# Expert rows gathered into eight buffers in turn instead of eleven

## The chip, the cores and the metric

One NeuronCore of a Trainium2 chip runs the whole program in one launch. The metric is the device time of an execution in microseconds (us); the time of a kernel is the median of its runs.

## The reference, cut to what matters

Two trunk layers are run on 384 tokens (128 context tokens and 256 latent tokens) of width 1024, in float32. Each layer ends in an expert layer (PEER): every token picks 16 of 16384 experts in each of 8 heads, and each expert is one row of `u` and one of `v`.

```python
e = (jnp.take_along_axis(i1, ci // PEER_TOPK, axis=-1) * N_KEYS
     + jnp.take_along_axis(i2, ci % PEER_TOPK, axis=-1))
g = jax.nn.softmax(sc, axis=-1)
act = jax.nn.gelu(jnp.einsum('thkd,td->thk', u[e], hb).astype(jnp.float32), approximate=False) * g
return jnp.einsum('thk,thkd->td', act.astype(hb.dtype), v[e])
```

So 384 x 128 = 49152 rows of 8 KB (1024 floats of `u`, then 1024 of `v`) are fetched by index in each layer.

## The kernel before

The tokens are three tiles of 128. In `experts()`, each tile takes 128 gathers (`SLOTS`). One gather is an indirect DMA issued by POOL (L2007): 128 indices, one for each partition, so 128 rows of 8 KB, 1.05 MB, land in one row buffer. Four gathers make a batch (`BATCH`), so a tile has 32 batches and a layer 96, numbered 0 to 95 here, and 384 gathers, numbered 0 to 383. The gathers of a layer run through its three tiles without a break.

For each batch the engines work in this order. VectorE takes a dot of each landed row's `u` half with the token's activations (L2420, one per gather), ScalarE puts the four dots through Gelu (L2095), VectorE spreads the results into a small matrix `Z` (L2432), and TensorE multiplies the `v` halves by it (L2228, eight matmuls, each recorded in two passes) and adds them up in two PSUM banks. The last matmul of a batch raises the semaphore `v_done` by one. Before the dots of a batch, TensorE lays the activations out over the partitions (L2150) and ScalarE copies them to SBUF (L2051). Between the batches of a tile, VectorE also does the routing of the next tile in pieces (top-16 searches, L2262 to L2311, and the choice of the indices, L2287 to L2340), as `expert_order()` hands them out; TensorE and ScalarE do the queries and scores for it. The third tile has no routing to do. At the end of a tile VectorE adds the sum to the residual (L2443, L2450).

Which row buffer a gather lands in is written out by hand in the list `ROW_OF`, one entry per gather of a layer. There are 14 buffers (`ROWS`), 0 to 9 and `ROW_C` (10), `ROW_G` (11), `ROW_E` (12), `ROW_S` (13). Buffers 2 to 9 lie in the ring of weights, which is free in this phase; the others lie on regions that the layer uses for something else at its start or its end. POOL issues the gathers in order. Ahead of each it waits for `v_done` to reach the batch of the gather that had the same buffer last (`use_before`), so that the rows there have been used. With the eleven buffers of the repeating part, gather n waits for the batch of gather n - 11; so the release by one batch lets four gathers go, of which three belong to one batch and one to the batch ahead of it.

SP, apart from this, loads the first weights of the next layer after 95 of the 96 batches (`load_ahead`), into the place of buffers 2 to 9, so the last four gathers of a layer use buffers elsewhere. Then a barrier of all engines ends the layer.

Of the kernel before, what the change touches and what calls it, by code (L numbers as in the profile page):

```python
# [25 lines left out]
T = 3  # L26
# [11 lines left out]
SLOTS = PH * TOPK  # L38
# [351 lines left out]
ROW_C, ROW_G, ROW_E, ROW_S = 10, 11, 12, 13  # L390
ROWS = 14
G_BATCHES = 11

ROW_OF = [0, 1, ROW_E, ROW_S, 2, 3, 4, 5, ROW_C, ROW_G] * 2 + [0, 1, ROW_E, ROW_S]
ROW_OF += [2, 3, 4, 5, ROW_C, ROW_G, 0, 1, ROW_S, 2, 3, 4]
ROW_OF += [5, ROW_C, ROW_G, 0, 1, 6, 7, 2, 3, 4, 5, ROW_C]
while len(ROW_OF) < T * SLOTS:
    ROW_OF += [0, 1, 6, 7, 2, 3, 8, 9, 4, 5, ROW_C]
ROW_OF = ROW_OF[:T * SLOTS - 10] + [9, ROW_C, 4, 5, 6, 7, 0, 1, ROW_E, ROW_C]


def last_batch(k, tiles=T):

    return max(n for n in range(tiles * SLOTS) if ROW_OF[n] == k) // BATCH

# [2198 lines left out]
```

How the kernel before makes its waits and increments, by code:

```python
    def load_weights(self, sp, l, upto):  # L564
        io = self.io
        while self.loaded < min(upto, len(self.chunks)):
            n = self.loaded
            kind, i = self.chunks[n]
            if n == self.extra:
                self.loaded += 1
                continue
            r = self.turn(n)
            if r >= RING:
                old = next(i for i in range(n) if i != self.extra and self.turn(i) == r - RING)
                sp.wait_ge(self.S["psum_full"], self.G.number(self.last[self.chunks[old]]) + 1)
            src, width = {
                "big": (io["w_big"], CHUNK), "again": (io["w_big"], CHUNK), "small": (io["w_small"], KD * 64),
                "uq": (io["w_uq"], KQ * 512), "ukv": (io["w_ukv"], 2048)}[kind]
            s = self.place(self.chunks[n])
            src = src[bass.ds(l, 1), i].rearrange("a p n -> p (a n)")
            sp.dma_start(self.arena[:, s:s + width], src).then_inc(self.S[f"weights_landed{r % RING}"], 16)
            self.loaded += 1
# [14 lines left out]
    def wait_weights(self, pe, chunk):  # L598
        n = self.chunks.index(chunk)
        if self.layer and n < AHEAD:
            pe.wait_ge(self.ahead[n], 16)
            return
        if n == self.extra:
            pe.wait_ge(self.S["extra_weights_landed"], 16)
        else:
            r = self.turn(n)
            ahead = len(range(r % RING, AHEAD, RING)) if self.layer else 0
            pe.wait_ge(self.S[f"weights_landed{r % RING}"], 16 * (r // RING + 1 - ahead))
```

## Time and profile before

| | us |
|---|---|
| median of 3 runs | 3520.26 |
| lowest and highest of them | 3517.33, 3525.12 |
| the profiled execution's span | 3522.7 |
| TensorE busy | 2721.0 |
| VectorE busy | 2085.1 |
| POOL busy | 978.9 |
| ScalarE busy | 829.0 |

The profiled execution's own time is its span, from the first to the last instruction; it lies within the three times. The page's busy times are for the whole span, in which stages of different kinds follow one another; the DMA rate by slices shows which of them move the expert rows. In the traces an idle time is put down to what ended it. A time to landing runs from the start of POOL's issue to the moment at which the whole gather is there.

### The profile page before, as it was taken

The numbers are of one execution on the slowest core, as the hardware profiler recorded it, in microseconds if no ns is written. First come the engines' busy times: TensorE is split into PE (matmuls) and PEld (weight loads), VectorE is DVE, ScalarE is ACT, GpSimd is POOL, SyncE is SP. The second block draws the span as 40 slices with busy tenths as digits, with TensorE's granted clock in tenths as the row PEclk, the third lists the DMA queues.
The fourth block names the chain that finished last, engine by engine and source line by source line (L and its number), as shares of the span: only waits on it lengthen the run. The fifth ranks groups of instructions, "written<-read, shape, count | busy, mean of one in ns | idle before, by whom it ended". The sixth has DMA issues, their size and how long they took to land. (4 is left out here: it accounts for less than half of the span.)

```text
span 3522.7 us, 41764 instructions
## 1 busy us (share of the span) xinstructions
PE 2721.0 (77%) x15518; PEld 1227.8 (35%) x15518; DVE 2085.1 (59%) x4857; ACT 829.0 (24%) x1940; POOL 978.9 (28%) x868
## 2 busy tenths in 40 slices
PE   7999899998656556656589999999986565566654
PEld 4555655565211101111055556555642111011110
DVE  4975641167696776555469566311766957765554
ACT  1126740032222111111111266300322221111111
POOL 0000410013445444444200004000244454444442
PEclk8999999998766665565699999999986676666656
DMA  5231542349999999999942315323599999999997
GB/s 221 101 112 67 200 166 110 138 160 414 420 417 420 421 417 416 418 421 421 399 164 99 113 72 217 143 96 133 227 420 420 411 420 421 416 417 416 421 421 301
DMA packets 135067, 1022.30 MB, mean 290 GB/s; under 512 B 15296, under 2 KB 17024, under 8 KB 25292
## 3 DMA queue, kind: packets, MB, share of 16 engines
q0 software_dynamic: 110592, 805.36, 55.3%
q1 hardware_dynamic: 20400, 201.50, 14.9%
q10 hardware_dynamic: 3872, 12.78, 1.0%
q8 instruction: 123, 2.02, 0.2%
q14 instruction: 80, 0.66, 0.1%
HBM read 1015.48 MB, written 4.10 MB: 289 GB/s over the span
## 5 line engine op out<-in xcount | busy, mean ns | idle before, releaser
L2420 DVE CUSTOM_DVE_ANT_0 arena<-arena 128x1024 f32<-128x1024 f32 x768 | 927.7, 1224 | 568.0 <-DMA arena<-in_experts_dram,arena 564.6
L2007 POOL DMA_INDIRECT arena<-in_experts_dram,arena x768 | 871.0, 1134 | 1216.3 <-PE bank L2228 879.2
L2228 PE MATMUL bank<-arena 128*32 128x512 f32 x3072 | 645.7, 987 | 703.4 <-DVE arena L2432 703.4
L2051 ACT COPY arena<-bank 128x512 f32<-128x512 f32 x544 | 298.1, 593 | 951.0 <-PE bank L2150 911.8
L2228 PEld LDWEIGHTS bank<-arena 128*32 128x32 f32 x3072 | 109.7, 151 | 1129.5 <-DVE arena L2432 879.3
L2150 PE MATMUL bank<-hn,consts 32*32 32x512 f32 x2240 | 319.4, 738 | 0.0
L899 DVE SCALAR_TENSOR_TENSOR arena<-arena,vec 128x399 f32<-128x399 f32 (+1 forms) x576 | 315.3, 624 | 0.0
L1003 PE MATMUL bank<-hT,arena 128*128 128x384 f32 x896 | 295.1, 493 | 10.0 <-PEq L662 10.0
L1684 PE MATMUL bank<-hT,arena 128*128 128x384 f32 x768 | 256.1, 487 | 0.0
L1003 PEld LDWEIGHTS bank<-hT,arena 128*128 128x128 f32 x896 | 172.5, 193 | 130.5 <-issue 15.0
L1847 DVE TENSOR_TENSOR arena<-bank,arena 128x384 f32<-128x384 f32 x32 | 17.8, 557 | 299.9 <-PE bank L1684 299.9
L1684 PEld LDWEIGHTS bank<-hT,arena 128*128 128x128 f32 x768 | 146.1, 191 | 102.9 <-issue 3.5
L1684 PE MATMUL bank<-arena 128*128 128x384 f32 x512 | 170.4, 486 | 0.0
L2150 PEld LDWEIGHTS bank<-hn,consts 32*32 32x32 f32 x2240 | 62.0, 124 | 308.1 <-issue 306.4
L2095 ACT ACTIVATE arena<-arena 128x4 f32<-128x4 f32 x192 | 39.6, 206 | 536.3 <-DVE arena L2420 536.2
L2150 PE MATMUL bank<-arena,consts 32*32 32x512 f32 x2112 | 154.2, 711 | 0.7 <-DVE arena L2373 0.7
L994 PE MATMUL bank<-arena,hT 128*128 128x512 f32 (+1 forms) x384 | 134.9, 513 | 0.0
L808 POOL TENSOR_TENSOR hn<-hn 2x512 f32<-2x512 f32 x4 | 5.0, 1257 | 442.7 <-DMA hn<-in_mod_rows_dram 437.4
L1980 POOL MEMSET arena<- 128x480 f32 x2 | 1.0, 498 | 454.6 <-POOLq L1872 454.6
L2203 PE MATMUL bank<-hT,arena 128*128 128x256 f32 x512 | 124.8, 402 | 0.0
L1684 PEld LDWEIGHTS bank<-arena 128*128 128x128 f32 x512 | 97.3, 190 | 67.8
L2203 PEld LDWEIGHTS bank<-hT,arena 128*128 128x128 f32 x512 | 100.9, 201 | 36.8 <-issue 20.9
(273 smaller groups left out, 2829.0 us busy)
## 6 DMA issues: line engine op xcount, KB each, us to landing
arena<-in_w_big_dram SPq DMA_DIRECT2D x84, 2048.0 KB, 8.8
arena<-sums_scratch ACTq DMA_DIRECT2D x24, 512.0 KB, 4.7
arena<-in_experts_dram,arena POOLq DMA_INDIRECT x768, 15.3
arena<-mod_scratch SPq DMA_DIRECT2D x8, 1024.0 KB, 12.9
arena<-in_w_uq_dram SPq DMA_DIRECT2D x6, 768.0 KB, 4.6
arena<-in_w_ukv_dram SPq DMA_DIRECT2D x2, 1024.0 KB, 4.8
arena<-in_h0T_dram SPq DMA_DIRECT2D x2, 1024.0 KB, 5.6
out_new_state_dram<-arena SPq DMA_DIRECT2D x8, 256.0 KB, 3.2
```

The lines of the kernel that those rows point to most:

```text
L899: ins = nc.vector.scalar_tensor_tensor(out=o, in0=i, scalar=w, in1=o, op0=ALU.mult, op1=ALU.add)
L994: mm = nc.tensor.matmul(K.bank(name)[:, 0:width], K.hT[:, k, t * P:(t + 1) * P], w[:, k, :], start=k == 0, stop=k == KD - 1)
L1003: mm = nc.tensor.matmul(K.bank(name)[:, 0:TOK], w[:, k, m * P:(m + 1) * P], K.hT[:, k, :], start=k == 0, stop=k == KD - 1)
L1684: mm = K.nc.tensor.matmul(K.bank(name)[:, 0:TOK], w[:, k, m * P:(m + 1) * P], src[:, k, :], start=k == 0, stop=k == KD - 1)
L1847: K.took(nc.vector.tensor_tensor(tmp[:, i % 2, 0:TOK], b, gs[:, i % 2, :], ALU.mult), name)
L2007: nc.gpsimd.indirect_dma_start(row(k), None, io["experts"], bass.IndirectOffsetOnAxis(ap=ei[:, t % 2, column(t, n):column(t, n) + 1], axis ...
L2051: K.took(nc.scalar.copy(spread_h[:, SPREAD_PLACES[place], c * 512:(c + 1) * 512], K.bank(name)[:, :]), name)
L2095: nc.scalar.activation(gel[:, j % 2, :], dots[:, j % 2, :], ACT.Gelu).then_inc(S["gelu_done"], 1)
L2150: mm = nc.tensor.matmul(K.bank(("spread", t, u, c))[32 * g:32 * g + 32, :], K.ident[rows, tok:tok + 1].to_broadcast([32, 32]), K.h2(t)[row ...
L2203: mm = nc.tensor.matmul(K.bank(("pq", m))[:, 0:2 * P], wt[:, k, (m % 4) * P:(m % 4 + 1) * P], K.hT[:, k, P:TOK], start=k == 0, stop=k == K ...
L2228: mm = nc.tensor.matmul(K.ps[ACC[c]][32 * a:32 * a + 32, :], Z[:, j % 2, a, 28 - 4 * r:60 - 4 * r], rw[:, D + c * 512:D + (c + 1) * 512], ...
L2420: nc.vector.tensor_tensor_reduce(out=U_rows, in0=U_rows, in1=spread_h[:, SPREAD_PLACES[spread_places()[n_use][0]], :], scale=1.0, scalar=0 ...
```

## The change

From a layer's 48th gather on, the repeating part of `ROW_OF` has eight buffers (0, 1, 6, 7, 2, 3, 8, 9) in place of eleven; buffers 4, 5 and `ROW_C` leave it. As the first eight of the eleven are the same, the first gather that gets another buffer is number 56. In the repeating part gather n then waits for the batch of gather n - 8, so all four gathers of a batch wait for one and the same batch, two before theirs. The last eight gathers of a layer, in place of the last ten, have buffers of their own order: 4 and 5, which nothing has used since gathers 45 and 46, then 6 and 7, then `ROW_E`, `ROW_C`, 0 and 1.

```diff
 while len(ROW_OF) < T * SLOTS:
-    ROW_OF += [0, 1, 6, 7, 2, 3, 8, 9, 4, 5, ROW_C]
-ROW_OF = ROW_OF[:T * SLOTS - 10] + [9, ROW_C, 4, 5, 6, 7, 0, 1, ROW_E, ROW_C]
+    ROW_OF += [0, 1, 6, 7, 2, 3, 8, 9]
+ROW_OF = ROW_OF[:T * SLOTS - 8] + [4, 5, 6, 7, ROW_E, ROW_C, 0, 1]
```

## Rows read from the trace of the kernel before

**Rows 1.** The page's span, and GB/s in the span's 40 equal slices.

```profile
span 3522.7 us, 41764 instructions
...
GB/s 221 101 112 67 200 166 110 138 160 414 420 417 420 421 417 416 418 421 421 399 164 99 113 72 217 143 96 133 227 420 420 411 420 421 416 417 416 421 421 301
```

**Rows 2.** The page's costliest groups: busy and mean ns, idle before and its releaser.

```profile
L2420 DVE CUSTOM_DVE_ANT_0 arena<-arena 128x1024 f32<-128x1024 f32 x768 | 927.7, 1224 | 568.0 <-DMA arena<-in_experts_dram,arena 564.6
...
L2007 POOL DMA_INDIRECT arena<-in_experts_dram,arena x768 | 871.0, 1134 | 1216.3 <-PE bank L2228 879.2
```

**Rows 3.** Busy time (count) of PE, PEld, DVE, ACT, POOL; clock, DMA share, GB/s.

```profile
1500.00:1600.00 100.00, 60.19 (x320) 10.74 (x320) 50.69 (x91) 13.17 (x29) 42.45 (x40) 0.62 1.01 421
...
2700.00:2800.00 100.00, 58.59 (x444) 11.11 (x448) 90.44 (x278) 21.61 (x48) 44.30 (x38) 0.61 1.00 413
```

**Rows 4.** Timeline of a quiet batch, layer 0: start us, us, what, idle before.

```profile
1562.02 1.22 DVE L2420 CUSTOM_DVE_ANT_0 arena<-arena 128x1024 f32<-128x1024 f32 x1 [1.25 <-DMA arena<-in_experts_dram,arena]
...
1563.76 3.64 PE L2228 MATMUL bank<-arena 128*32 128x512 f32 x16 [4.10 <-DVE arena L2432]
...
1567.70 1.33 POOL L2007 DMA_INDIRECT arena<-in_experts_dram,arena  x1 [4.88 <-PE bank L2228]
...
1571.97 1.22 DVE L2420 CUSTOM_DVE_ANT_0 arena<-arena 128x1024 f32<-128x1024 f32 x1 [1.24 <-DMA arena<-in_experts_dram,arena]
```

**Rows 5.** Source view, line L2007: each layer's first gather, layer 1, then layer 0.

```profile
L2007 POOL DMA_INDIRECT arena<-in_experts_dram,arena x1: 982/982/982, 2513.4 to 2513.4; - x1
...
DMA to landing us min/median/max: 5.6/5.6/5.6
...
L2007 POOL DMA_INDIRECT arena<-in_experts_dram,arena x1: 1112/1112/1112, 766.4 to 766.4; - x1
...
DMA to landing us min/median/max: 5.9/5.9/5.9
```

**Rows 6.** Timeline of POOL's issues: start us, us, what, idle before.

```profile
982.87 1.09 POOL L2007 DMA_INDIRECT arena<-in_experts_dram,arena  x1 [7.08 <-PE bank L2228]
...
1007.69 1.92 POOL L2007 DMA_INDIRECT arena<-in_experts_dram,arena  x1 [10.15 <-PE bank L2228]
...
3174.92 1.27 POOL L2007 DMA_INDIRECT arena<-in_experts_dram,arena  x1 [3.71 <-PE bank L2228]
...
3196.60 1.96 POOL L2007 DMA_INDIRECT arena<-in_experts_dram,arena  x1 [6.02 <-PE bank L2228]
```

**Rows 7.** Source view, L2007: time to landing of the gather issued at 982.87.

```profile
DMA to landing us min/median/max: 12.4/12.4/12.4
```

**Rows 8.** Source view, L2007: time to landing of the gather issued at 3174.92.

```profile
DMA to landing us min/median/max: 14.1/14.1/14.1
```

**Rows 9.** Windows of 1 us, layer 1's first gather, columns of rows 3.

```profile
2515.00:2516.00 1.00, 0.51 (x5) 0.32 (x3) 1.00 (x2) 0.45 (x1) 0.69 (x2) 1.00 1.08 205
...
2516.00:2517.00 1.00, 0.82 (x7) 0.82 (x8) 0.96 (x3) 0.13 (x1) 0.90 (x1) 1.00 0.89 377
...
2517.00:2518.00 1.00, 1.00 (x12) 1.00 (x11) 0.96 (x2) 0.62 (x2) 0.79 (x1) 1.00 1.03 434
```

**Rows 10.** Source view, L2007, 1500 to 1700: duration ns min/median/max.

```profile
L2007 POOL DMA_INDIRECT arena<-in_experts_dram,arena x79: 933/937/1903, 1500.0 to 1698.7; - x79
```

**Rows 11.** DMA queues, 764 to 1682.25: packets, MB, share of 16 engines.

```profile
q0 software_dynamic: 51659, 376.25, 98.9%
```

**Rows 12.** DMA queues, 1500 to 1700.

```profile
q8 instruction: 5, 0.08, 0.2%
...
q14 instruction: 5, 0.04, 0.1%
```

**Rows 13.** Timeline of VectorE, three dots of late tile 2 in layer 0.

```profile
1599.31 1.22 DVE L2420 CUSTOM_DVE_ANT_0 arena<-arena 128x1024 f32<-128x1024 f32 x1 [1.26 <-DMA arena<-in_experts_dram,arena]
...
1602.77 1.23 DVE L2420 CUSTOM_DVE_ANT_0 arena<-arena 128x1024 f32<-128x1024 f32 x1 [2.23 <-DMA arena<-in_experts_dram,arena]
...
1682.28 1.22 DVE L2420 CUSTOM_DVE_ANT_0 arena<-arena 128x1024 f32<-128x1024 f32 x1 [1.26 <-DMA arena<-in_experts_dram,arena]
```

## The prediction, made before the changed kernel was built

> **What bounds the kernel now.** I read the page first: the row of GB/s by slices has two plateaus near 420, about ten of the 40 slices each; those are the two gather phases, one per layer, and nothing else in the kernel comes near that rate [rows 1]. The costliest groups come next: the 768 dots on VectorE (L2420) wait 564.6 us for gathers, and the gathers on POOL (L2007) wait 879.2 us for TensorE's release [rows 2]. Which of the two is the bound is decided by the stretches: in 1500 to 1600 and in 2700 to 2800 alike the DMA engines' share is 1.00 or 1.01, at 413 and 421 GB/s, though VectorE is busy 51% in one and 90% in the other [rows 3]. So the transfers bound the phase, and POOL's wait costs nothing as long as they never run dry.
>
> The ring's turn is read in a quiet batch, number 76 of layer 0 (a layer has 96 batches of four gathers). Its last row lands at 1562.02, when the dot that waited for it starts; the eight TensorE matmuls begin at 1563.76 and take 3.64 us; POOL issues the gathers that this released from 1567.70 on, the first taking 1.33 us; the last row of batch 77 lands at 1571.97 [rows 4]. Three numbers come out. A batch lands every 9.95 us, so a gather takes 2.487 us. Release stands R = 1567.70 - 1562.02 = 5.68 us behind the landing. And the first issue costs p = 1.33 us.
>
> **What the change does to this.** With eleven buffers in turn, the release by batch k lets gathers 4k+11 to 4k+14 go; seven gathers (4k+4 to 4k+10) are then already issued. With eight it lets 4k+8 to 4k+11 go, and only four are ahead. Each gather from the 56th on (numbers 48 to 55 keep their buffers) loses three gathers of lead, 7.46 us. No instruction is added or removed: 768 gathers, dots and releases stay, and POOL, VectorE, TensorE and SP keep their order. All of the cost or gain is in whether the DMA engines run dry.
>
> **The price of a late release.** A transfer stream without gaps wants gather 4k+8 to land five gathers after 4k+3, at 5 x 2.487 = 12.43 us. How soon can it land? The nearest rows are each layer's first gather, which finds the gather queue empty: 5.6 us from an issue of 0.98 us, 5.9 us from one of 1.11 us [rows 5]. That is 4.62 and 4.79 us behind POOL's end; I take 4.70. So no time is lost while R + p stays at or under 12.43 - 4.70 = 7.73. The quiet batch has 5.68 + 1.33 = 7.01: it keeps a margin of 0.72 us, where eleven buffers gave it 8.2.
>
> By the Trainium skill, page "DMA: Bandwidth & Descriptors", section "Anatomy of one DMA — SWDGE (gpsimd) path", one such transfer costs about 2.0 us and its bytes at 436 GB/s; for 1.05 MB that is an estimate of 4.4 us where the trace has 4.62 and 4.79. With it each of the twelve stalls below would be 0.3 us shorter, 29.9 us in all instead of 33.5.
>
> I went through batches 12 to 91 of both layers, those that release a gather with a new distance (later ones release the last eight, which get two or more buffers that have long been free). Landing is the issue's start and its time to landing, or the start of a dot that waited; where nobody waited I add 2.487 us per gather to the last one known. Of the 160 batches 132 stay under 7.73, most by about 0.7; 28 do not. The first is batch 18 of layer 0 (landed about 975.23, issue at 982.87 for 1.09 us, so 8.73, an excess of 1.00), the last is batch 64 of layer 1 (landed 3174.92 + 14.1 = 3189.02, issue at 3196.60 for 1.96 us, so 9.54 and 1.81), and the worst is batch 20 of layer 0 (landed 982.87 + 12.4 = 995.27, issue at 1007.69 for 1.92, so 14.34 and 6.61) [rows 6 to 8]. They are late because VectorE still does routing work for the next tile, or a tile's end, when the rows land; eleven buffers hide that, eight don't.
>
> The excesses don't add up within a run of late batches. Where batch 20 lets the stream slip by 6.61 us, everything behind it lands 6.61 us later while VectorE works on, so the next batches' lateness against the stream is smaller by as much. A run costs its worst batch. Runs and their worst, layer 0: batch 18 1.00, 20 to 29 6.61, 32 1.82, 45 3.50, 54 2.52, 64 1.78, together 17.23. Layer 1: 18 0.61, 20 to 27 5.98, 32 1.83, 45 3.31, 54 2.72, 64 1.82, together 16.27. **The sum is 33.5 us**, 17.2 before the barrier of layer 0 and 16.3 before that of layer 1; both go into the span, as nothing else runs beside a phase's end.
>
> Bounds. Above: if VectorE's backlog doesn't shrink during a stall, all 28 excesses count, 40.9 + 30.7 = 71.6 us. Below: landing is not what keeps the engines busy; data is. In layer 1 the first gather's issue ends at 2514.4 and its data flows from 2515 on, so 0.6 us behind it; 582 KB have moved by 2517, and at 434 GB/s the 1.05 MB are through at about 2518.1, 0.9 us before the landing at 2519.0 [rows 5, 9]. The stream then runs dry 0.9 us before 9.95, and R + p may reach 9.05 - 0.6 = 8.45; twelve stalls shorter by 0.72 (one vanishes) leave 25.0 us. If also the smaller runs vanish, because a single late batch is caught up, only the two worst remain: 6.61 + 5.98 - 2 x 0.72 = 11.2 us. I take 33.5, as it rests on a landing seen twice.
>
> POOL's first issue is now on the path, and it is 1.33 us in the quiet batch and 1.92 to 1.96 in late ones, against 0.98 for the lone one [rows 4 to 6]. At 0.94 everywhere (the quickest in the trace [rows 10]) the same sum would be 24.9. The Trainium skill, page "SBUF — State Buffer", section "SBUF: two separate sides", has a rule that speaks against this change: a gather's descriptors are written by GpSimd, which VectorE can lock out of their shared port. The trace agrees in kind, as these long issues stand where VectorE runs dots.
>
> **The end of a phase.** Buffers 4, 5, 12 and 10 come back for the last eight; 376 and 377 wait for nothing, 378 to 383 for batches up to 92 instead of 93. As the stream is full there, that is worth nothing, and costs nothing: a landing follows its predecessor. SP's loads for the next layer still wait for 95 batches, and start as much later as these do.
>
> **The rivals.**
> *No change.* Two batches of buffers are enough, late batches included, as a batch in flight covers a batch in work. It decides at R + p = 7.73: 132 of 160 batches are for it, batch 20 with 14.34 against it, and a stall of 6.6 us can't be won back from a stream that has no spare rate. Time 3520. This is what the Trainium skill, page "Trainium Kernel Development and Optimization", section "Best Practices", asks for, to double-buffer so that transfers and work overlap; its trace here bears that out for the quiet batches alone.
> *Much slower.* The quiet batches stall as well. Their margin is 0.72 us, and each 0.1 us beyond it costs 132 x 0.1 = 13 us. A mechanism is there: the 16 DMA engines don't keep step. By 1682.25, 356 gathers of layer 0 had landed, but the queue had moved 376.25 MB, which is 358.8 gathers of 1.0486 MB (128 rows of 8 KB): on the mean the engines ran some 2.8 gathers ahead of the slowest [rows 11, 13]. Eight buffers allow them 0.7 us. What now hits an engine that is ahead goes unseen; instruction fetches do (five on one queue, five on another in 200 us [rows 12]), while only three gaps show in the landings of that stretch, at batches 71, 80 and 89, each some 0.95 us as where a dot waited 2.23 us instead of 1.26 [rows 13]. If the other seven show too, 7 x 0.95 us per 200 us over some 1650 us are 55 us: 3520 + 33 + 55 = 3608.
> *Faster.* The gaps of 0.95 us come from that drift (some 24 of them in batches 13 to 95 of the two layers); a short queue keeps the engines together and they vanish. Worth 24 x 0.95 = 23 us, so 3497 if at the same time no batch stalls. Against it: a landing goes by the slowest engine, and a shorter queue doesn't make that one quicker.
>
> **How the numbers follow.** The profiled execution spans 3522.7 us, 2.4 above the median of 3520.26 and inside the three times shown (3517 to 3525) [rows 1]; the sum goes on the median: 3520.3 + 33.5 = 3554. Chances: forecast 0.69 (its own range 3545 to 3592), much slower 0.20, no change 0.08, faster 0.03. Half of "much slower" lies under 3597, and the low bound with only two stalls is 3531; the range is 3533 to 3597. A measurement of this kernel tells 0.2%, 7 us, from no change. Faster 0.03, same 0.08, slower 0.89.
>
> **What would show it.** Right: dots waiting over 3.5 us for a gather around batch 22 of either layer and behind batches 45 and 54; a DMA share below 1 there; full share in tile 2. Wrong upward: GB/s under 415 in tile 2, or batches there at over 10.1 us. Wrong downward: batches 20 to 29 landing as evenly as now.

## The result, and the profile after

The changed kernel takes **3626.84 us** (3622.52 to 3633.42, 4 runs) against 3522.69 us of the kernel before beside it, a ratio of **1.0297 [1.0284, 1.0310]**: about 104 us more, where 33.5 were forecast, and past the upper end of the range (3597). The two profiled executions differ by 99.4 us. Layer 1's first gather is issued at 2564.11 instead of 2513.38, so 50.7 us of it lie ahead of that and 48.7 behind it: each of the two gather phases is longer by about 50 us, and nothing else is.

The page of the changed kernel, its span, GB/s in 40 slices and the two groups that answer to [rows 1, 2]:

```profile
span 3622.1 us, 41764 instructions
...
GB/s 227 103 99 81 212 139 93 129 260 420 399 372 394 393 386 382 389 398 401 404 173 96 130 64 243 93 93 130 323 420 383 382 388 389 398 392 398 389 398 322
...
L2420 DVE CUSTOM_DVE_ANT_0 arena<-arena 128x1024 f32<-128x1024 f32 x768 | 931.3, 1226 | 676.0 <-DMA arena<-in_experts_dram,arena 670.7
...
L2007 POOL DMA_INDIRECT arena<-in_experts_dram,arena x768 | 870.1, 1133 | 1310.6 <-PE bank L2228 980.5
```

The instructions are the same 41764. The dots wait 670.7 us for gathers, 106 more than before; POOL waits 101 more for TensorE's release. The plateaus are what to look at: both begin at 420, with the gathers that still have their old buffers, and then stand at 372 to 404 to the end of the layer. A few stalls would leave dips in a plateau at 420; here the whole plateau is lower. The stretches say the same (columns as in [rows 3]):

```profile
1500.00:1600.00 100.00, 62.11 (x304) 10.67 (x304) 48.63 (x86) 12.61 (x28) 39.37 (x36) 0.55 0.98 395
...
2800.00:2900.00 100.00, 57.33 (x512) 12.88 (x512) 77.03 (x229) 23.30 (x49) 43.67 (x36) 0.65 0.93 374
```

In 2800 to 2900 lie late batches of layer 1. In 1500 to 1600 lies the third tile of layer 0, where VectorE has little but dots and no late batch was forecast, and it moves 395 GB/s instead of 421. By tiles of layer 0 (landing of batches 31, 63 and 95 behind the layer's first gather) the change costs 12.4, 22.7 and 17.2 us; the forecast had 7.6, 7.8 and 1.8.

A quiet batch of that tile, number 74 of layer 0, in the timeline of the changed kernel (start us, us, what, idle before):

```profile
1568.86 1.67 POOL L2007 DMA_INDIRECT arena<-in_experts_dram,arena  x1 [4.54 <-PE bank L2228]
...
1573.44 1.23 DVE L2420 CUSTOM_DVE_ANT_0 arena<-arena 128x1024 f32<-128x1024 f32 x1 [1.23 <-DMA arena<-in_experts_dram,arena]
...
1577.57 1.23 DVE L2420 CUSTOM_DVE_ANT_0 arena<-arena 128x1024 f32<-128x1024 f32 x1 [2.45 <-DMA arena<-in_experts_dram,arena]
```

The release that it waited for, by batch 72, came in time: 5.36 us behind that batch's last landing at 1563.50, and with the issue 7.03, well under 7.73. POOL's issue ends at 1570.53, so by the forecast the gather may land from 1575.23 on and is due at 1573.44 + 2.49 = 1575.93. It lands at 1577.57, **7.04 us behind POOL's end** and not 4.70. Over batches 66 to 91 of layer 0 the mean R is 5.69 and the mean p 1.32, as forecast; yet a batch takes (1763.01 - 1487.59) / 26 = 10.59 us, where before it took (1713.01 - 1451.71) / 26 = 10.05 (last rows of batches 65 and 91). That is 0.54 us a batch, mostly at its first gather. But the loss is uneven. In these batches 13 first gathers were issued with the same 5.3 to 5.5 us to spare before an unbroken stream would have had them landed; five of them lost nothing, the others 0.2 to 1.8 us.

### The profile page after: what moved, and what is told of

Same layout as the page of the kernel before. It is cut to its first block and busy times, and to the rows that moved or that the text cites. A ratio compares the mean times of both kernels' runs of the same rounds, so it can differ in the third digit from the quotient of the medians.

```text
span 3622.1 us, 41764 instructions
## 1 busy us (share of the span) xinstructions
PE 2735.6 (76%) x15518; PEld 1229.1 (34%) x15518; DVE 2089.0 (58%) x4857; ACT 829.1 (23%) x1940; POOL 977.7 (27%) x868
## 3 DMA queue, kind: packets, MB, share of 16 engines
q1 hardware_dynamic: 20400, 201.50, 14.5%
## 5 line engine op out<-in xcount | busy, mean ns | idle before, releaser
L2420 DVE CUSTOM_DVE_ANT_0 arena<-arena 128x1024 f32<-128x1024 f32 x768 | 931.3, 1226 | 676.0 <-DMA arena<-in_experts_dram,arena 670.7
L2007 POOL DMA_INDIRECT arena<-in_experts_dram,arena x768 | 870.1, 1133 | 1310.6 <-PE bank L2228 980.5
L2150 PE MATMUL bank<-hn,consts 32*32 32x512 f32 x2240 | 339.8, 771 | 0.0
L2150 PE MATMUL bank<-arena,consts 32*32 32x512 f32 x2112 | 141.6, 659 | 1.8 <-DVE arena L2373 1.7
```

Source lines behind the costliest of these rows:

```text
L2007: nc.gpsimd.indirect_dma_start(row(k), None, io["experts"], bass.IndirectOffsetOnAxis(ap=ei[:, t % 2, column(t, n):column(t, n) + 1], axis ...
L2150: mm = nc.tensor.matmul(K.bank(("spread", t, u, c))[32 * g:32 * g + 32, :], K.ident[rows, tok:tok + 1].to_broadcast([32, 32]), K.h2(t)[row ...
L2420: nc.vector.tensor_tensor_reduce(out=U_rows, in0=U_rows, in1=spread_h[:, SPREAD_PLACES[spread_places()[n_use][0]], :], scale=1.0, scalar=0 ...
```

## The experiments

At the start three accounts stood for the loss in quiet batches. **Drift**: the DMA engines no longer run ahead of each other, so instruction fetches show (the "much slower" rival). **Restart**: a stream that gets its next gather late starts again slowly. **Buffers**: something in the eight places themselves. Landings below are read from dots that waited for a gather.

### More buffers

```diff
-    ROW_OF += [0, 1, 6, 7, 2, 3, 8, 9]
-ROW_OF = ROW_OF[:T * SLOTS - 8] + [4, 5, 6, 7, ROW_E, ROW_C, 0, 1]
+    ROW_OF += [0, 1, 6, 7, 2, 3, 8, 9, ROW_C]
+ROW_OF = ROW_OF[:T * SLOTS - 8] + [4, 5, 2, 3, ROW_E, ROW_C, 0, 1]
```

> Nine buffers in turn in place of eight (one more gather of lead, 2.49 us). Drift theory: the 16 DMA engines are hit one at a time by instruction fetches (about 1.3 us each) and need some lead to absorb them; the quiet batches' margin grows from 0.72 to 3.2 us, more than one fetch, so nearly all of the loss in quiet batches goes; what is left is the late batches beyond 10.2 us, about 4.1 + 1.0 in layer 0 and 3.5 + 0.8 in layer 1: 3530 to 3540 in all. Late-batch theory (my prediction's): the same late batches, 3532. Restart theory (a loss of some 0.5 us at every release, whatever the lead): 3520 + 70 + 10 = 3600.

Nine buffers take 3536.11 us (8 runs), a ratio of 1.0040 [1.0028, 1.0052].

```diff
-    ROW_OF += [0, 1, 6, 7, 2, 3, 8, 9]
+    ROW_OF += [0, 1, 6, 7, 2, 3, 8, 9, 4, 5]
```

> Ten buffers in turn (two more gathers of lead than eight). Drift theory: margin 5.7 us, only batch 20 of each layer is still late by 1 to 2 us; some hits on one engine twice may show: 3522 to 3530. Late-batch theory: 3523. Restart theory: about 3590.

Ten take 3523.55 us, 0.9998 [0.9985, 1.0011]. One buffer more brings back 91 of the 104 us. The stretch from 1500 to 1600 of the kernel with nine buffers:

```profile
1500.00:1600.00 100.00, 62.06 (x320) 10.75 (x320) 51.62 (x92) 13.84 (x31) 41.93 (x41) 0.60 1.01 419
```

The quiet batches are back at 10.05 us. What is left lies in the first tile, where the latest batches are: 5.5 us in layer 0 and 5.1 in layer 1, and nothing in the other tiles. So the latest batches cost what lead can't cover, as forecast. Lead is the time from the end of POOL's issue to the moment at which an unbroken stream would have the gather landed. The quiet loss begins between 5.4 us of lead (eight buffers: 12.43 - 7.01) and the next step, 7.9 us (nine).

### Waits without the change of buffers

```diff
-                        pool.wait_ge(S["v_done"], old // BATCH + 1)
+                        pool.wait_ge(S["v_done"], max(old // BATCH, own // BATCH - 2 if own >= 56 else 0) + 1)
```

with the list of eleven buffers.

> Eleven buffers as before, but from gather 56 on each gather also waits for the batch two before its own, as the eight buffers make it do. Nothing else differs from the kernel before. If the loss is one of lead (every theory of mine: late batches, drift, restart), the time is that of the changed kernel, 3627 within 10. If it lies in the buffers themselves (which addresses turn, or how soon one is written again), the kernel before's 3522.

3627.22 us, 1.0304 [1.0243, 1.0365]: the whole loss, with eleven buffers. It is the waits and not the places; "buffers" falls.

### Instruction fetches

SP's stream with 100 waits that are satisfied at once, behind each batch from 32 to 91:

```diff
+            for j in range(NB, T * NB - 4):
+                sp.wait_ge(S["v_done"], j)
+                for _ in range(100):
+                    sp.wait_ge(S["masks"], 6)
```

> Eight buffers, and SP, which has nothing else to do there, runs 100 waits that are already satisfied after each of the batches 32 to 91 of both layers: 6.4 KB of instructions a batch, some 47 instruction fetches of 16 KB more in all, and no work on any other engine. Drift theory: each fetch holds one DMA engine for about 1.3 us and with no lead shows in the landings, 30 to 61 us on top of the changed kernel's 3627: 3657 to 3688. Restart theory and late-batch theory: no effect, 3627 within 7.

> Eleven buffers (the kernel before) with the same 100 satisfied waits of SP after each of the batches 32 to 91. Drift theory: the engines that are ahead absorb most fetches; as three of ten fetches showed before, 0.3 x 47 x 0.95 = 13 us on top of 3522, so 3522 to 3540, and in any case well under half of what the same waits cost with eight buffers. Restart theory and late-batch theory: 3522.

With eight buffers 3630.59 us, 1.0303 [1.0259, 1.0346], which can't be told from the changed kernel's 3626.84; with eleven 3537.48, 1.0044 [1.0032, 1.0055], 14.5 us above the kernel before. The page's queues, first with eight and then with eleven, against 80 packets on this queue in both kernels without the waits:

```profile
q14 instruction: 128, 1.04, 0.1%
```

```profile
q14 instruction: 127, 1.04, 0.1%
```

The trace has these waits from about batch 61 on and not from 32, so nearly all of the added packets fall into the third tiles (27 and 29 on this queue there with eleven buffers, against 5 and 6 before). The batches 66 to 91 of layer 0 show what they cost: with eleven buffers 10.33 us a batch instead of 10.05, with eight 10.57, where the changed kernel has 10.59.

The same with 64 satisfied waits on TensorE ahead of each of those batches' matmuls:

```diff
+                    for _ in range(64 if NB <= j < T * NB - 4 else 0):
+                        pe.wait_ge(S["masks"], 6)
                     pe.wait_ge(S["z_ready"], j + 1)
```

> Eight buffers, and TensorE runs 64 waits that are already satisfied ahead of its own wait for the sums in each of the batches 32 to 91, where it idles: some 30 more fetches of 16 KB on its own instruction queue in both layers, about twice as many as it has there. SP's fetches of 8 KB (0.3 us each) may have been too short to use up an engine's lead of 0.7 us; these are 1.2 to 1.3 us. Drift theory: each shows, 1.0 to 1.3 us, so 30 to 39 us more: 3657 to 3666. Restart theory (the loss is at each release's first gather, fetches are covered by the stall itself): 3627 within 10.

> Eleven buffers (the kernel before) with the same 64 satisfied waits of TensorE. Drift theory: the lead of some 6 us absorbs them at first; 15 more in a layer are 19 us on the engines that they hit, so if they always hit the same one, up to 13 us a layer shows: 3522 to 3548. Restart theory: 3522 to 3548 as well; what it says differently is the kernel with eight buffers.

3627.43 us with eight, 3520.87 with eleven: nothing in either. It adds only 16 packets (139 on q8 against 123), so this pair is the weaker one. Together they run against the drift account: 48 more fetches should have cost more with eight buffers than with eleven, and it is the other way round (nothing that shows, against 14.5 us). Fetches don't make the loss.

### Splitting the work that makes batches late

```diff
-PART_PIECES = 10
+PART_PIECES = 11
...
                     yield
                     chosen(hot, hf, f1, e1, heads)
+                    yield
                     chosen(hot, lf, f1[:, 1:16, :], e2, heads)
```

> Eight buffers, and the routing's choice of indices, one piece of some 8 us of VectorE ahead of a batch's dots, is cut into two pieces for two batches. Late-batch theory: batches 45 and 54 are then no longer late by 2.5 to 3.5 us each, 12 us less in the two layers (3615), and the long run in the first tile changes by a few us either way. If the late batches are not what costs, 3627.

3614.53 us, 1.0268 [1.0236, 1.0299], 12 below the changed kernel, with eight buffers, though the two intervals still touch. The profiled executions differ by 5.7 us (3616.4 against 3622.1), and 4.4 and 1.3 us of it arise between batches 44 and 58 of the two layers, where the divided piece stands. So these late batches do cost, between some 6 and 12 us, where the working had 12. The quiet batches of the third tile are unchanged (10.62 us).

### How soon a gather can land

What is left is the price of 4.70 us. With eleven buffers, so that nothing but one wait holds a gather back, the first gather of each batch from 56 on was made to wait for a dot of the batch ahead:

```diff
+                    if own >= 56 and own % BATCH == 0:
+                        pool.wait_ge(S["dot_done"], own - 3)
```

> Eleven buffers as before; from gather 56 on the first gather of each batch also waits for the second dot of the batch ahead of its own, so in a quiet batch it is issued about 4.0 us behind the landing of the batch two before it (5.7 us with eight buffers, at 1.33 us an issue). Landing account (a lone gather's 4.7 us behind POOL's issue): margin 2.8 us, no loss in quiet batches, 3522 to 3530. Restart account (the stream needs the next gather's issue earlier than that, or it runs dry and starts again slowly): nine buffers, 3.2 us of margin, lost nothing in the quiet batches, eight with 0.7 us lost 0.62 us a batch; so 0 to 0.3 us a batch here, 3522 to 3570.

With `own - 2` in the same place:

> The same with the third dot of the batch ahead: issue about 6.5 us behind the landing in a quiet batch, 0.8 us later than with eight buffers, though the issue itself may be 0.4 us shorter. Landing account: margin 0.3 us, so still no loss in quiet batches, and some 20 us for the late ones: 3540. Restart account: eight buffers' 0.62 us a batch and 0.4 to 0.8 us more, so 1.0 to 1.4 us in each of the quiet batches, 3670 to 3740. Lock account (VectorE's dots block POOL's descriptors just behind the issue): here POOL's first issue falls between two dots, so the quiet batches lose little: 3540 to 3570.

The edit waits for the first and for the second dot of the batch ahead; the texts above call each of them one too high. Measured: 3648.58 us, 1.0362 [1.0329, 1.0395], and 3918.82 us, 1.1129 [1.1079, 1.1180]. Both totals lie outside what either account gave. The reason for the first is not in the quiet batches: layer 0 loses 27.7 us in the first tile, 30.7 in the second and 5.2 in the third, since the dot that now releases stands behind routing work on VectorE in the first two: from batch 16 on it starts 2.7 us behind its row's landing on the mean in the first tile, 1.1 in the second and 0.0 in the third. The third tile is the clean test. Its timelines, first of the one with the first dot:

```profile
1645.88 1.23 DVE L2422 CUSTOM_DVE_ANT_0 arena<-arena 128x1024 f32<-128x1024 f32 x1 [0.81 <-DMA arena<-in_experts_dram,arena]
...
1647.88 0.94 POOL L2009 DMA_INDIRECT arena<-in_experts_dram,arena  x1 [4.94 <-DVE arena L2422]
...
1653.39 1.23 DVE L2422 CUSTOM_DVE_ANT_0 arena<-arena 128x1024 f32<-128x1024 f32 x1 [1.26 <-DMA arena<-in_experts_dram,arena]
...
1655.88 1.23 DVE L2422 CUSTOM_DVE_ANT_0 arena<-arena 128x1024 f32<-128x1024 f32 x1 [0.81 <-DMA arena<-in_experts_dram,arena]
```

The gather issued at 1647.88 lands at 1655.88, 7.06 us behind POOL's end, and 2.49 behind its predecessor: no loss. So it is in all of that stretch (lead 7.09 on the mean, 10.04 us a batch). With the second dot:

```profile
1649.87 0.94 POOL L2009 DMA_INDIRECT arena<-in_experts_dram,arena  x1 [7.73 <-DVE arena L2422]
...
1652.84 1.23 DVE L2422 CUSTOM_DVE_ANT_0 arena<-arena 128x1024 f32<-128x1024 f32 x1 [1.24 <-DMA arena<-in_experts_dram,arena]
1658.05 1.23 DVE L2422 CUSTOM_DVE_ANT_0 arena<-arena 128x1024 f32<-128x1024 f32 x1 [3.53 <-DMA arena<-in_experts_dram,arena]
```

The lead is only 1652.84 + 2.49 - 1650.81 = 4.52 us. By the forecast's 4.70 this would cost 0.2 us a batch. The gather lands 7.24 us behind POOL's end, and the batch loses 2.7; over batches 66 to 91 of layer 0 the mean is 4.57 us of lead, 2.22 of loss at the first gather, so 6.79 from POOL's end to landing. Here the windows of 1 us show the engines' side of it:

```profile
1649.00:1650.00 1.00, 0.04 (x4) 0.00 (x0) 0.10 (x2) 0.59 (x1) 0.13 (x1) 0.50 0.96 393
1650.00:1651.00 1.00, 0.00 (x0) 0.00 (x0) 0.64 (x1) 0.00 (x0) 0.81 (x1) 0.50 0.30 123
1651.00:1652.00 1.00, 0.00 (x0) 0.00 (x0) 0.59 (x2) 0.00 (x0) 0.89 (x1) 0.50 0.86 172
1652.00:1653.00 1.00, 0.00 (x0) 0.00 (x0) 0.17 (x1) 0.00 (x0) 0.69 (x2) 0.50 0.70 254
1653.00:1654.00 1.00, 0.00 (x0) 0.00 (x0) 1.00 (x2) 0.00 (x0) 0.69 (x2) 0.50 0.97 369
...
1655.00:1656.00 1.00, 1.00 (x8) 0.20 (x4) 0.00 (x0) 0.00 (x0) 0.00 (x0) 0.50 0.79 254
```

The rate falls at 1650, though the gather that lands at 1652.84 is still to come: most engines are through with it some 2 us before it lands. And behind the new issue it doesn't come back at once.

The last run tells a slow landing in general from a slow landing behind others: `own - 1`, so that POOL ends half a us after the queue's last landing.

```diff
-                        pool.wait_ge(S["dot_done"], own - 3)
+                        pool.wait_ge(S["dot_done"], own - 1)
```

> Eleven buffers as before; the first gather of each batch from the 56th gather on also waits for the third dot of the batch ahead of it, so that its issue stands about 2.0 us behind the landing of the gather two before it and POOL's end about 0.5 us behind the last landing: nothing is left in the queue. Account A: any gather of the phase needs about 6.7 us from POOL's end to its landing, as the first gathers of e10_release_6us did (4.57 us of lead and 2.22 us of loss). Then a quiet batch of tile 2 takes 2 x 2.49 + 2.0 + 0.94 + 6.7 = 14.6 us, 2.3 us more than there, and the time is about 3919 + 160 x 2.3 = 4287 us. Account B: a queue that has run dry starts again as the lone first gather of a layer, 4.70 us behind POOL's end, and only a gather that is issued behind others that are under way takes longer. Then a quiet batch takes 12.6 us, 0.3 us more than there, and the time is about 3919 + 160 x 0.3 = 3967 us.

One run: 4188.7 us. A batch of the third tile takes 14.03 us, between the two accounts. The timeline and the windows of 1 us (columns as in [rows 3]):

```profile
1695.02 0.94 POOL L2009 DMA_INDIRECT arena<-in_experts_dram,arena  x1 [9.84 <-DVE arena L2422]
1696.27 1.25 POOL L2009 DMA_INDIRECT arena<-in_experts_dram,arena  x1 [0.30 <-issue]
...
1695.49 1.22 DVE L2422 CUSTOM_DVE_ANT_0 arena<-arena 128x1024 f32<-128x1024 f32 x1 [1.24 <-DMA arena<-in_experts_dram,arena]
1700.53 1.23 DVE L2422 CUSTOM_DVE_ANT_0 arena<-arena 128x1024 f32<-128x1024 f32 x1 [3.37 <-DMA arena<-in_experts_dram,arena]
1704.30 1.23 DVE L2422 CUSTOM_DVE_ANT_0 arena<-arena 128x1024 f32<-128x1024 f32 x1 [2.53 <-DMA arena<-in_experts_dram,arena]
1706.78 1.22 DVE L2422 CUSTOM_DVE_ANT_0 arena<-arena 128x1024 f32<-128x1024 f32 x1 [1.25 <-DMA arena<-in_experts_dram,arena]
```

```profile
1693.00:1694.00 1.00, 0.00 (x0) 0.00 (x0) 0.98 (x1) 0.00 (x0) 0.00 (x0) 0.50 0.28 115
1694.00:1695.00 1.00, 0.00 (x0) 0.00 (x0) 0.25 (x2) 0.00 (x0) 0.00 (x0) 0.50 0.06 25
1695.00:1696.00 1.00, 0.00 (x0) 0.00 (x0) 0.51 (x1) 0.00 (x0) 0.94 (x1) 0.50 0.00 0
...
1700.00:1701.00 1.00, 1.00 (x9) 0.20 (x8) 0.47 (x1) 0.00 (x0) 0.00 (x1) 0.50 0.66 229
```

Each account is right for one gather. The first, into an empty queue, lands 4.57 us behind POOL's end, and 4.70 on the mean (1.99 of lead and 2.71 of loss): the lone price holds wherever the queue has run dry. The second, issued 1.25 + 0.30 us later behind a gather under way, lands 6.78 behind its own end, 7.03 on the mean (4.70 + 2.49 + 1.39 - 1.55), and loses 1.39 us of its own against the 2.49 that the stream needs. The third and fourth lose nothing. The windows show the stop, no bytes at all in 1695 to 1696, and at 1700, around the first landing, a rate of 229 GB/s with three more gathers issued.

### Shorter dots

With eight buffers, the third tile's dots over 64 of the 1024 columns, the others left out, and a copy on ScalarE ahead of each Gelu there, so that the release comes at about the old time:

```diff
-                        U_rows = row(ROW_OF[t * SLOTS + n])[:, 0:D]
+                        wide = D if t < T - 1 else 64
+                        U_rows = row(ROW_OF[t * SLOTS + n])[:, 0:wide]
...
+                    if t == T - 1:
+                        nc.scalar.copy(K.hn[:, 0, :], K.hn[:, 0, :])
```

> Eight buffers; in the third tile the dots take 64 of the 1024 columns, so VectorE is all but idle there, and ScalarE copies a buffer of 128 x 1024 ahead of each Gelu to keep the release as late as it was. Lock account: with VectorE out of POOL's way the third tile loses nothing, 0.55 us x 64 batches less than the changed kernel: about 3592. Restart account: the loss stays, but POOL's first issue is 0.94 us in place of 1.33, so up to 0.4 us a batch less: 3600 to 3627, and the third tile still loses 0.2 us a batch or more.

3607.35 us, 1.0245 [1.0213, 1.0277]. The view of POOL's line from 1500 to 1700, first of this kernel and then of the changed one (duration ns min/median/max):

```profile
L2007 POOL DMA_INDIRECT arena<-in_experts_dram,arena x78: 932/937/947, 1504.2 to 1699.5; - x78
```

```profile
L2007 POOL DMA_INDIRECT arena<-in_experts_dram,arena x76: 935/941/1979, 1505.9 to 1699.0; - x76
```

Without long dots beside it no issue takes over 0.95 us. R + p falls from 7.01 to 5.52 + 0.94 = 6.46, and a batch takes (1757.26 - 1488.70) / 26 = 10.33 instead of 10.59 us. The Trainium skill's rule on the port that VectorE and GpSimd share (page "SBUF — State Buffer", section "SBUF: two separate sides") agrees with these two rows. What it can explain is half a us of the path and not the rest: R + p is now 1.27 under the forecast's threshold, and the batches still lose.

### The term, from four sides

With eight buffers the first gather of batch k + 2 lands R + p + L behind batch k's last row, L being the time from POOL's end to landing, and the other three follow at 2.487. Two batches so take R + p + L + 7.46. Leaving out the 0.10 us a batch that the kernel before loses too:

| kernel | us a batch | L and how |
|---|---|---|
| eight buffers | 10.59 | 2 x 10.49 - 7.46 - 7.01 = 6.51 |
| short dots | 10.33 | 2 x 10.23 - 7.46 - 6.46 = 6.54 |
| first dot of the batch ahead | 10.04 | 7.09 is enough |
| second dot | 12.35 | 6.79, read directly |
| third dot, first gather | 14.03 | 4.70, into an empty queue |
| third dot, second gather | | 7.03, read directly |

So on the mean a gather that is issued behind others lands 6.5 to 7.0 us after POOL's end, one into an empty queue after 4.70. The first two rows are worked out from the time of a batch, and take in gathers that lost nothing, which land just when the stream has them due; the rows with the second and the third dot are read by themselves. The means hide scatter, so none of them is a fixed price: with eight buffers the first gathers of batches 66 to 91 of layer 0 that lost over 0.3 us landed 6.1 to 7.6 us behind POOL's end, and five with no loss after 5.4.

## Why the prediction was wrong

**What bounds the kernel: right.** Transfers do; what changes is how full the stream is, and VectorE, TensorE and POOL are as busy as before.

**The ring's turn: right.** R of 5.68 and p of 1.33 were read from the kernel before and stand at 5.69 and 1.32 after.

**"How soon can it land?": wrong, and this is the step that failed.** The prediction put 4.70 us there, from each layer's first gather [rows 5], and had "no time is lost while R + p stays at or under 12.43 - 4.70 = 7.73". The number is right for the gather it was read from; twenty-six restarts gave it again. But those find an empty queue, and with eight buffers the queue isn't empty when the release comes: it holds about two gathers. For that case L is about 6.5 on the mean, the threshold about 5.9, and the quiet batch, which seemed to have 0.72 us to spare, is 1.1 over it. As a release rules the batch after next, that is 0.55 us a batch. This 6.5 comes from the time of a batch, so it only restates the loss; the 6.79 and 7.03 that were read by themselves give 0.7 and 0.8 us a batch, somewhat more than the 0.54 measured. By the working of the prediction, 132 quiet batches x 0.55 = 73 and the late runs' 33.5 make about 106; the spans show 99.4.

A nearer row stood in the same trace: the kernel before, the third gather of layer 1, two issues behind the first of [rows 5]:

```profile
L2007 POOL DMA_INDIRECT arena<-in_experts_dram,arena x1: 996/996/996, 2515.9 to 2515.9; - x1
...
DMA to landing us min/median/max: 10.0/10.0/10.0
```

It lands at 2515.9 + 10.0 = 2525.9, which is 6.9 us behind the first gather's 2519.0 and not the 4.97 of two gathers in stream. A gather behind a lone one was already 1.9 us late there. That row put the 4.70 in doubt for a gather behind others, and the margin of the quiet batches with it.

**The lower bound: wrong too.** It had data end 0.9 us before the landing and so allowed R + p up to 8.45; the quiet batches lose at 7.01. The windows of the third-dot run show 115, 25 and 0 GB/s in the three us before and around the landing at 1695.49: in that batch most engines are through about two us ahead of it. With 2.0 for 0.9 the same sum gives 9.95 - 2.0 - 0.6 = 7.35, under the 7.73 and not over it. That is still more than 7.01, so an early end of the data alone doesn't make the loss.

**Late batches: right in kind.** The run with the piece of routing split in two gained 6 us by its profile and 12 by the medians, where this part of the sum gave 12 for it, and nine buffers lose only where the latest batches are. Their sizes were not measured one by one; each now starts from a lower threshold and lands in a stream that has already slipped.

**The rivals.** "Much slower" named the place (quiet batches) and the price (13 us for each 0.1 us; 0.55 gives 73). Its mechanism, instruction fetches that hit engines without a lead, fell: added fetches cost nothing that shows with eight buffers, and 14.5 us with eleven. That the engines don't keep step, on which it was built, does show: each of the 16 engines reports the landing of its share, and in batches 66 to 91 of layer 0 the first and the last report of a gather stand 7.3 us apart on the mean with eleven buffers and 1.9 with eight. But the run that waits for the first dot has 1.9 as well and loses nothing there, so holding the engines together is not what costs. "No change" fails by the same rows: two batches of buffers in turn are too few in the quiet batches as well, for which the prediction had them borne out. "Faster" needed the quiet stretch to lose less than before, and it loses 0.54 us a batch more.

**What would show it.** "GB/s under 415 in tile 2, or batches there at over 10.1 us" was the sign for wrong upward; in the third tile, which the prediction numbers 2, the profile has 395 and 10.59.

By the Trainium skill, page "DMA: Bandwidth & Descriptors", section "Anatomy of one DMA — SWDGE (gpsimd) path", the estimate for one such transfer was 4.4 us. Counted from the end of POOL's issue, the traces come near it for an empty queue (4.62, 4.79, 4.70 on the mean; 5.6 and 5.9 from the issue's start) and not for a gather behind others (6.5 to 7.0 on the mean).

**Open.** Why a gather behind others takes some 2 us longer is not settled. The rows show that the engines don't end a gather together, and that the rate comes back unevenly behind a late issue; which of the two makes up the 2 us was not told apart. They also show that the engines aren't idle all that time: from 1651 to 1652 of the second-dot run they are busy 0.86 of the time and move 172 GB/s, and the lone first gather starts with 1.08 at 205 [rows 9], where a full stream has 1.01 at 421 [rows 3]. So just behind a late issue a byte takes about twice the engines' time; why, no run shows. The end of a phase, costed at nothing, was not tried by itself.

## What to carry to other kernels

A margin of a few tenths of a us is no margin until the price on its other side is read from the case it is used for: a latency taken from an empty queue was too low here for a queue that is nearly empty. Look for the second and third transfer of a burst, not only for the first. And a ring is cheap in its last step and dear in the next: here eleven and ten buffers were equal, nine cost 0.4% and eight 3%, since the lead fell from 7.9 us to 5.4, where 7.1 lost nothing and 6.0 (the short dots) still lost 0.3 us a batch; so read the lead in us for each number of buffers.

## What was not expected of the hardware

With eleven buffers, where the stream is full, an instruction fetch on SP's queue cost 0.30 us on the mean (14.5 us for 47 more packets of 8 KB); with eight, where the stream has gaps of its own, 48 more cost nothing that shows. After the queue has run dry, the second gather loses 1.39 us beyond what the first lost, so a full stop cost about 4.1 us a time here and not only the wait for the first landing.
